# Hybrid decoder step: other places in the order for gated values, decode steps and down tiles

### Which function is being tuned?

```python
def finish_layer(x, ssd_out, att, mla_out_g, w_out, ffn_norm_g, w_gate, w_up, w_down):
    b, t = x.shape[:2]
    mla_out = rmsnorm(att.reshape(b, t, MLA_WIDTH), mla_out_g)
    h = x + jnp.concatenate([ssd_out, mla_out], axis=-1) @ w_out
    n = rmsnorm(h, ffn_norm_g)
    return h + (jax.nn.silu(n @ w_gate) * (n @ w_up)) @ w_down
...
    def update(carry, k, v, mask):          # decode attention, over pages of 128 cached rows
        m, l, acc = carry
        sc = jnp.einsum('bshd,bkhd->bhsk', qf, k.astype(jnp.float32)) * ATTN_SCALE
        m_new = jnp.maximum(m, jnp.max(sc, axis=-1))
        p = jnp.exp(sc - m_new[..., None])
        corr = jnp.exp(m - m_new)
        acc = acc * corr[..., None] + jnp.einsum('bhsk,bkhd->bhsd', p, v.astype(jnp.float32))
        return m_new, l * corr + jnp.sum(p, axis=-1), acc
```

### Which lines change?

In the feed forward VectorE makes the gated values of unit 2 (`products(2)`) ahead of step 3 of the second half's sums, and those of unit 3 ahead of steps 4 to 7; before, unit 2 came behind step 3 and unit 3 behind step 7. ScalarE takes the tanh of units 2 and 3 ahead of the high parts of those sums. In the down projection the decode rows collect in bank 2 instead of 3, and the row tiles go round the bank pairs 6, 0, 4 instead of 4, 6, 0. In the mixing block the last decode row's five TensorE steps stand three chunks later, VectorE makes the low parts of output weights 5 and 7 and scales the attention rows of tile 1 ahead of the decode row's score normalisation, and small operations on ScalarE and GpSimd trade places. No instruction is added or left out apart from one wait (`last_use(3)`).

```diff
@@ -2674,8 +2674,8 @@
 
         att_rstd(0)
         low_parts(0)
+        att_rstd(1)
         weights.low(pool, 4)
-        att_rstd(1)
         weights.low(pool, 6)
         for i in range(NT + 1):
             if i < LAST:
@@ -2707,9 +2707,9 @@
         att_square(0)
         d.rstd(act, NS - 1, 1)
         high_parts(0)
+        att_square(1)
         weights.high(act, 6)
         weights.high(act, 7)
-        att_square(1)
         for i in range(NT + 1):
             R = rows(i)
             if i == 1:
@@ -2788,21 +2788,21 @@
         scale_att(0)
         keep_mix(0, 1)
         weights.low(dve, 3)
+        weights.low(dve, 5)
+        weights.low(dve, 7)
+        scale_att(1)
         d.finish(dve, NS - 1, 1, 1)
-        weights.low(dve, 5)
-        scale_att(1)
-        d.finish(dve, NS - 1, 1, 2)
-        weights.low(dve, 7)
         for j in range(2):
             keep_mix(1, j)
+        d.finish(dve, NS - 1, 1, 2)
+        residual(0)
         d.finish(dve, NS - 1, 1, 3)
         d.finish(dve, NS - 1, 1, 4)
-        residual(0)
         scale_att(2)
         normed(0)
-        d.keep_output(dve, NS - 1)
         for j in range(2):
             keep_mix(2, j)
+        d.keep_output(dve, NS - 1)
         d.merge(dve)
         residual(1)
         dve.wait_ge(d.stored, 32)
@@ -2848,23 +2848,23 @@
                 out(ins, name + "_ready")
 
         def between(i, k):
-            if i == 0 and k == 3:
+            if i == 0 and k == 6:
                 d.max_turned(pe, NS - 1)
-            if i == 0 and k == 6:
+            if i == 1 and k == 0:
                 d.max_spread(pe, NS - 1)
-            if i == 1 and k == 0:
+            if i == 1 and k == 3:
                 d.weigh(pe, NS - 1, 1)
-            if i == 1 and k == 2:
+            if i == 1 and k == 5:
                 d.gather_output(pe, NS - 1)
-            if i == 1 and k == 4:
+            if i == 1 and k == 7:
                 d.up(pe)
             if k == (4 if i == 0 else 2) and i < LAST:
                 turn_ssd(i + 1)
                 turn_att(i + 1)
-            if i == 2 and k == 3:
+            if i == 2 and k == 4:
                 pe.wait_ge(d.S["att_done"], 1)
                 turn_norms(0)
-            if i == 2 and k == 5 or i > 2 and k == 4:
+            if i == 2 and k == 6 or i > 2 and k == 4:
                 turn_norms(i - 1)
 
         def project(i):
@@ -2885,8 +2885,8 @@
                                         stop=(k == KM - 1 and m is mix_lo))
             out(ins, "o_ready")
 
+        turn_ssd(0)
         d.scores_back(pe, NS - 1, NG - 1)
-        turn_ssd(0)
         turn_att(0)
         for i in range(NT + 1):
             project(i)
@@ -3029,7 +3029,7 @@
         return u % 2
 
     def down_bank(n):
-        return (4, 6, 0)[n % 3]
+        return (6, 0, 4)[n % 3]
 
     def rows_free(f, j):
 
@@ -3250,14 +3250,12 @@
         tanh_left(1)
         tanh_right(1)
         high_weights(2)
-        high_turned(1, T1)
-        high_turned(1, T3)
         tanh_left(2)
         tanh_right(2)
-        high_turned(1, T2)
-        high_turned(1, T4)
         tanh_left(3)
         tanh_right(3)
+        for t in (T1, T3, T2, T4):
+            high_turned(1, t)
         for u in range(4, UNITS):
             if not direct(u):
                 keep_p1(u)
@@ -3439,10 +3437,11 @@
         weight_sums(2)
         wait(dve, "s_by_dve", 4)
         dve.wait_ge(up.lo_done, 2)
-        turn_sums(1, (1, 2, 3))
+        turn_sums(1, (1, 2))
         products(2)
+        turn_sums(1, (3,))
+        products(3)
         turn_sums(1, (4, 5, 6, 7))
-        products(3)
         wait(dve, "consts", 1)
         for u in range(4, UNITS):
             if direct(u):
@@ -3466,7 +3465,7 @@
         for i in range(PARTS):
             if i == PARTS - 1:
                 wait(dve, "sample_down", PARTS)
-                out(dve.tensor_scalar(acc_s[:, :], ps[:, 3, :], 1.0, None, ALU.mult), "acc_done")
+                out(dve.tensor_scalar(acc_s[:, :], ps[:, 2, :], 1.0, None, ALU.mult), "acc_done")
             for t in range(NT):
                 add(i, t)
                 if t == 5 and i + 1 < PARTS:
@@ -3583,10 +3582,10 @@
             wait(pe, "wd_loaded", 16 * (i + 1))
             wait(pe, "hid_s_done", i + 1)
             if i == 0:
-                last_use(3)
+                last_use(2)
             for j in range(4):
                 fi, c = j // 2, j % 2
-                ins = pe.matmul(ps[CG * j:CG * (j + 1), 3, :], hid_s[q][:, fi, :], wd_raw[:, fi, c * 512:(c + 1) * 512],
+                ins = pe.matmul(ps[CG * j:CG * (j + 1), 2, :], hid_s[q][:, fi, :], wd_raw[:, fi, c * 512:(c + 1) * 512],
                                 start=(i == 0), stop=(i == PARTS - 1))
             out(ins, "sample_down")
 
@@ -3602,6 +3601,7 @@
                 after(pe, "added", n - 2)
                 if i == PARTS - 1 and t == 2:
                     wait(pe, "acc_done", 1)
+                    last_use(3)
                     for c in range(2):
                         ins = pe.matmul(ps[0:NS, 2 + c, :], sum_s[:, c, :], acc_s[:, :], start=True, stop=True)
                     out(ins, "sample_ready")
```

### Where does the old version spend its time?

How to read it: one execution, slowest core, us unless ns; L and a number is a source line. 1 busy time by engine, 2 the same in 40 slices (tenths; PEclk the granted TensorE clock), 3 DMA queues, 4 the chain that set the end, 5 groups by cost and what they waited for, 6 DMA issues and landing times. The chain is left out here.

```text
span 1911.6 us, 36012 instructions
## 1 busy us (share of the span) xinstructions
PE 1855.1 (97%) x13682; PEld 1555.8 (81%) x13682; DVE 1289.6 (67%) x2197; ACT 715.7 (37%) x1421; POOL 672.5 (35%) x548
## 2 busy tenths in 40 slices
PE   7999999899799999999999899999999999999999
PEld 5997888666587777777777687999999999877776
DVE  5655677777457567656766665968888888555565
ACT  5544444454344444444445222223223233211110
POOL 4663323100146233332334333444545545222221
PEclk9999999899999999999999999999999999999999
DMA  5675221843201244322321312122322322333222
GB/s 188 203 219 157 78 106 62 192 104 104 75 14 23 57 150 104 84 61 60 98 67 35 144 67 78 58 76 70 91 77 67 98 70 70 119 137 139 94 95 98
DMA packets 206261, 186.01 MB, mean 97 GB/s; under 512 B 64409, under 2 KB 179986, under 8 KB 205962
## 3 DMA queue, kind: packets, MB, share of 16 engines
q1 hardware_dynamic: 204906, 182.63, 31.3%
q0 software_dynamic: 144, 1.08, 0.3%
q10 hardware_dynamic: 1040, 0.00, 0.0%
HBM read 139.77 MB, written 43.93 MB: 96 GB/s over the span
## 5 line engine op out<-in xcount | busy, mean ns | idle before, releaser
L2299 POOL TENSOR_TENSOR s_b_latT<-s_b_latT_hi,s_b_latT_lo 128x1024 f32<-128x1024 f32 x64 | 153.8, 2403 | 327.4 <-DVE s_b_latT_lo L2371 327.4
L2398 DVE TENSOR_REDUCE s_b_ssq<-s_b_ksq 128x8 f32<-128x512 f32 x256 | 172.3, 683 | 116.3 <-ACT s_b_ksq L2243 114.5
L2243 ACT ACTIVATE s_b_ksq<-sm_ps 128x512 f32<-128x512 f32 x256 | 152.9, 598 | 205.1 <-PE sm_ps L2491 167.4
L2491 PE MATMUL sm_ps<-s_b_wk_hi,s_b_latT_hi 128*128 128x512 f32 x512 | 207.2, 405 | 5.6 <-ACT s_b_ksq L2243 5.4
L2491 PE MATMUL sm_ps<-s_b_wk_hi,s_b_latT_lo 128*128 128x512 f32 x512 | 200.6, 392 | 0.0
L2491 PE MATMUL sm_ps<-s_b_wk_lo,s_b_latT_hi 128*128 128x512 f32 x512 | 200.1, 391 | 0.0
L3420 DVE TENSOR_TENSOR f_y<-sm_ps,f_y 128x1024 f32<-128x1024 f32 x80 | 97.6, 1223 | 99.5 <-PE sm_ps L3612 99.2
L3612 PE MATMUL sm_ps<-f_wd_hi,f_hid_hi 128*128 128x512 f32 x352 | 140.7, 400 | 0.6 <-DVE f_s L3390 0.6
L3612 PE MATMUL sm_ps<-f_wd_lo,f_hid_hi 128*128 128x512 f32 x352 | 140.6, 399 | 0.0
L3612 PE MATMUL sm_ps<-f_wd_hi,f_hid_lo 128*128 128x512 f32 x352 | 139.2, 395 | 0.0
L3517 PE MATMUL sm_ps<-f_t_hi,f_s_hi 128*128 128x256 f32 (+1 forms) x456 | 129.7, 284 | 0.0
(11 more groups left out here) (483 smaller groups left out, 5081.0 us busy)
## 6 DMA issues: line engine op xcount, KB each, us to landing
p_latn<-in_cache_kv_latent SPq DMA_DIRECT2D x256, 128.0 KB, 2.0
f_hid_raw<-s_hid SPq DMA_DIRECT2D x11, 1032.0 KB, 4.9
f_wd_raw<-in_w_down SPq DMA_DIRECT2D x11, 1024.0 KB
f_a_raw<-in_w_gate SPq DMA_DIRECT2D x21, 512.0 KB, 3.9
f_a_raw<-in_w_up SPq DMA_DIRECT2D x21, 512.0 KB, 4.9
s_hid<-f_ea SPq DMA_DIRECT2D x44, 128.0 KB, 1.7
t_w_raw<-in_w_in SPq DMA_DIRECT2D x8, 640.0 KB, 6.8
t_seg<-s_acs SPq DMA_DIRECT2D x9, 512.0 KB, 5.1
```

Of the source, the lines that this page charges most:

```text
L2243: out(act.activation(ksq[j % 2][:, :], ps[:, 3 + j % 2, :], ACT.Square, scale=QK ** -0.5), "sq_done")
L2299: out(pool.tensor_tensor(out=flat(latT), in0=flat(latT_hi).bitcast(F32), in1=flat(latT_lo).bitcast(F32), op=ALU.add), "sum_done")
L2398: out(dve.tensor_reduce(ssq[p][:, GP * g + j, :], by_head(ksq[j % 2][:, :], NOPE), AXX, ALU.add), "red_done")
L2491: ins = pe.matmul(ps[:, 3 + j % 2, :], l[g % 2][:, c, j, :], w[:, c, :], start=(c == 0 and l is latT_hi and w is wk_hi), stop=(c == 1 and ...
```

### What were the times without the change?

| | |
|---|---|
| time, median of 3 (lowest to highest) | 1913.43 us (1913.05 to 1914.89) |
| the profiled execution: its own time, its span | 1913.33 us, 1911.6 us |
| TensorE (PE) busy | 1855.1 us, 97% of the span |
| VectorE (DVE) busy | 1289.6 us, 67% |
| ScalarE (ACT), GpSimd (POOL) busy | 715.7 us, 672.5 us |
| mean granted TensorE clock | 0.988 of full speed |

### What was expected?

The prediction took TensorE, busy for 97% of the span, to bound the kernel. It summed 6.5 + 2.5 + 1.2 = 10.2 us saved, giving 1903.2 us, range 1899 to 1909, with 0.92 for faster.

### What happened to the run time?

Faster: a run takes 0.51% less time than it did.

The changed kernel takes 1904.46 us (median of 5, 1901.9 to 1906.41) against 1913.05 us (median of 5, 1912.89 to 1914.89). The ratio is 0.9949, with a 95% interval of 0.9939 to 0.996, so it is faster by 0.5%, 7.7 to 11.7 us of 1913.05. The profiled execution took 1901.9 us, with a span of 1900.2 us and a mean granted clock of 0.992. TensorE is busy for 1847.6 us, 7.5 us less than before, with the same 13682 matmuls.

A forecast was written before the change was run, and what follows sets the result against it.

The forecast's parts named there:

- 6.5 us in the feed forward: Feed forward: without TensorE's stop ahead of unit 4, the idle time and the slow matmuls behind it both go, saving 6.5 us.
- 2.5 us in mixing: Mixing: moving the decode row's steps three chunks later cuts TensorE's 2.81 us stop ahead of the turned maxima, saving 2.5 us.
- 1.2 us in the down projection: Start of the down projection: the bank collecting the decode rows costs 1.2 us; the new one is read earlier, saving that.
- the stop of 3.5 us ahead of unit 4: Feed forward: TensorE stands 3.5 us because VectorE reads unit 2's gate only after four sums; this wait should go.
- 3.0 us of half clock behind it: Feed forward: unit 4's 84 matmuls take 12.94 us against unit 6's 9.94 us; these 3.0 us more should go.
- the four sums that stood on VectorE ahead of unit 2's values: Feed forward, VectorE: these take 11.18 us and delay its reading of unit 2's gate; the change leaves two ahead.
- unit 2's bank free about 5 us before TensorE asks for it: Feed forward: with unit 2's values after two sums instead of four, VectorE frees the bank about 5 us before TensorE's need.
- over 5 us that the new place gives the decode row: Mixing: three chunks of 1.4 us each and the transposes give the decode row over 5 us.
- about 3 us that VectorE brings its maxima later: Mixing: two more splits of 1.22 us and a scaling ahead of the maxima make VectorE about 3 us later.

### Why the prediction came out right, and where its account did not

The forecast was 1903.2 us, 10.2 us less, made of 6.5 us in the feed forward, 2.5 us in mixing and 1.2 us in the down projection. Measured were 1904.46 us and a ratio of 0.9949. By stretches of the trace the three places gave 6.5, about 1.5 and 1.9 us, 9.9 us together, and up to 1.6 us more in executions where the clock had fallen in the down projection. The main cause is the feed forward: with its order alone changed the kernel took 1907.56 us against 1913.71 us (0.9965), and the stretch from its first matmul to that of unit 6 fell from 75.33 to 68.80 us.

**The feed forward: right sum, wrong parts.** The prediction added the stop of 3.5 us ahead of unit 4 and 3.0 us of half clock behind it. It blamed the four sums that stood on VectorE ahead of unit 2's values. It counted unit 2's bank free about 5 us before TensorE asks for it; measured were 3.4 us (VectorE's reading ends at 1228.22, unit 4's first matmul starts at 1231.62), mostly because the first two of the four sums take 6.68 of the 11.18 us. What set the old stretch was the chain of VectorE down to unit 3's values, and a good part of that chain was not sums: VectorE stood twice for a tanh that ScalarE had put behind the high parts of the sums. VectorE's timeline of the kernel before shows both waits, 2.46 and 1.49 us:

```profile
1236.12 0.42 DVE L3351 SCALAR_TENSOR_TENSOR f_ea<-f_ea,sm_ps 128x256 f32<-128x256 f32 x1 [2.46 <-ACT f_ea L3211]
...
1244.40 0.42 DVE L3351 SCALAR_TENSOR_TENSOR f_ea<-f_ea,sm_ps 128x256 f32<-128x256 f32 x1 [1.49 <-ACT f_ea L3211]
```

ScalarE's timeline of the kernel before: it stands 14.54 us for the sums, splits two of them, and only then takes the tanh of unit 2, which the kernel after takes at 1217.66.

```profile
1233.69 2.06 ACT L3174 ACTIVATE f_t_hi<-f_t_raw 128x1056 fp32r<-128x1056 f32 x2 [14.54 <-DVE f_t_raw L3294]
1235.65 0.36 ACT L3211 ACTIVATE f_ea<-sm_ps 128x256 f32<-128x256 f32 x1
```

VectorE's timeline of the kernel after: both readings follow sums without a wait, 43.4 us and 47.9 us behind the feed forward's first matmul at 1184.42 (before, 50.3 and 58.6 us behind the one at 1185.80).

```profile
1221.09 6.68 DVE L3292 TENSOR_TENSOR f_t_raw<-f_t_raw,nT_lo 128x1024 f32<-128x1024 f32 x2
1227.80 0.42 DVE L3349 SCALAR_TENSOR_TENSOR f_ea<-f_ea,sm_ps 128x256 f32<-128x256 f32 x1
...
1232.30 0.42 DVE L3349 SCALAR_TENSOR_TENSOR f_ea<-f_ea,sm_ps 128x256 f32<-128x256 f32 x1
```

Step by step: with ScalarE's order alone changed, the stretch fell by 4.1 us (75.33 to 71.24); with unit 2's values moved as well, by 1.6 us more (to 69.65); with unit 3's as well, by 0.85 us (to 68.80). So about five eighths of the gain came from ScalarE's order, which the prediction did not mention. VectorE's new order can't be had without it: in the old order ScalarE splits the sums T1 and T3 ahead of unit 2's tanh, and that split waits for step 3 of the sums, which VectorE would now make only behind unit 2's values (read from the program, not run).

**The half clock was no term of its own.** With the stop filled by 30 matmuls whose results nobody reads, the clock stayed at full speed for the next 48 matmuls, so the clock does fall for TensorE's stop, as forecast (in the kernel before it was 0.50, that is 1.2 GHz, from 1236.60 to 1242.90 us). But the time did not fall (1914.76 against 1913.71 us, ratio 1.0002): TensorE then stood 2.30 us at the fifth product of unit 4, whose bank held unit 3's gate until VectorE read it. In the kernel before it came there just in time, at 1245.21, 0.4 us behind the end of VectorE's reading (1244.40 + 0.42). Two kernels in which the feed forward was as before (one with the down projection's banks changed alone, one with mixing) say the same: there the clock fell for a shorter part of unit 4, TensorE stood 1.02 and 0.75 us at the fifth product instead, and the stretch was 75.33 and 75.41 us, as before. A slow engine ahead of a wait costs nothing as long as the wait ends at the same moment. The forecast of 6.5 us held because the change shortened VectorE's chain to unit 3's values by 10.7 us (58.6 to 47.9 us), more than both terms, so that TensorE never stops. The prediction looked at unit 2's bank alone; that the change freed unit 3's bank in time as well is luck as far as its account goes. With unit 3's values left in their old place the stretch was 69.65 us, 0.85 us short of the sum.

**Mixing: over-sized, by 0.5 to 1 us as the stretches show it.** The prediction counted 2.5 us, from over 5 us that the new place gives the decode row and about 3 us that VectorE brings its maxima later. These two figures by themselves leave a little over 2 us. Measured from the block's first transpose (1053.53 us before, 1053.80 us after), TensorE asks for the maxima 4.9 us later (at 1063.81 before and 1068.98 after, which is the start of the step less its wait) and VectorE has them 3.4 us later (at 1066.56 before and 1070.26 after). So 1.5 us of the stop of 2.81 us are saved and 1.34 us stay. With the mixing order alone changed the kernel took 1910.02 us against 1913.71 us (0.9982, interval 0.9973 to 0.9992), which doesn't settle the size; mixing itself took 130.6 us against 132.1 us at the middle and 132.6 us in the mean of six executions with the old order.

Why VectorE is 3.4 and not 2.9 us later (two splits of 1.22 us and a scaling of 0.48 us) is argued and not shown; the nearest reason is the 0.46 us that the scaling waits for GpSimd. VectorE's and GpSimd's timelines of the kernel after:

```profile
1057.45 4.86 DVE L1458 TENSOR_TENSOR w_lo<-w_raw,w_hi 128x1024 fp32r<-128x1024 f32 x3
1062.77 2.62 DVE L2742 TENSOR_SCALAR m_at<-m_at,m_st_at 128x512 f32<-128x512 f32 x1 [0.46 <-POOL m_st_at L2661]
1067.94 0.43 DVE L2022 TENSOR_TENSOR s_b_ssq<-s_b_ssq,s_b_rs 128x256 f32<-128x256 f32 x1
1069.19 0.43 DVE L2026 TENSOR_TENSOR s_b_sraw<-s_b_sraw,s_b_rs 128x256 f32<-128x256 f32 x1
...
1061.30 1.43 POOL L2661 TENSOR_TENSOR m_st_at<-m_st_at,r_mhalf 128x1 f32<-128x1 f32 x1
1062.69 4.94 POOL L1458 TENSOR_TENSOR w_lo<-w_raw,w_hi 128x1024 fp32r<-128x1024 f32 x2
```

VectorE's operations are longer where GpSimd works: three splits take 4.86 us where one alone took 1.22 us, and the scaling takes 2.62 us where it took 0.48 us. But this isn't new in the kernel after. Before, the score normalisation stood beside GpSimd's splits, and two of its operations, 0.43 us each after, took about 2.5 us (VectorE's timeline of the kernel before):

```profile
1060.09 2.48 DVE L2022 TENSOR_TENSOR s_b_ssq<-s_b_ssq,s_b_rs 128x256 f32<-128x256 f32 x1
1063.39 2.52 DVE L2026 TENSOR_TENSOR s_b_sraw<-s_b_sraw,s_b_rs 128x256 f32<-128x256 f32 x1
```

Summed over the operations up to the maxima, what VectorE loses in this way is about 5.2 us before and 5.5 us after (an estimate that takes 1.22 us for a split alone, 0.48 us for the scaling and 0.43 us for each of the score operations), so the new order moves this loss to other operations and hardly adds to it. The Trainium skill ("SBUF — State Buffer", section "SBUF: two separate sides") says that VectorE and GpSimd share a pair of ports that one instruction holds to its end while the other engine's waits, where VectorE's has two operands in SBUF or uses a two-port mode. The trace agrees in so far as the same VectorE operation with two operands took 2.48 us beside a GpSimd split and 0.43 us with GpSimd idle; no run here changed GpSimd's work alone.

**The down projection: under-sized.** The prediction took the first of two stops, 1.2 us, and left out the second of 0.65 us and the clock. With the banks alone changed the kernel took 1911.19 against 1913.71 us (0.9988, interval 0.9978 to 0.9997), and the stretch from unit 6 to the end fell by 1.9 us, or by 3.5 us against executions in which the half clock followed the stops. The errors of mixing and of the down projection nearly cancelled, which is luck.

### What carries over to other kernels?

When a stop on the bottleneck engine is to be removed, follow the engine that releases it further back: here the release came late less for the work that stood ahead of it than for a third engine's order, and moving four short ScalarE operations (the tanh of two units) ahead of long waits gave 4.1 of 6.5 us. Before a second term such as a slow clock behind the stop is added, look for the next wait behind it; if the engine arrives there just in time, the slow stretch hides that wait and is worth nothing by itself.

### What did the runs show of the hardware?

The same two stops of about 1.2 and 0.6 us at the start of the down projection were followed by TensorE's lower clock in two profiles (first part 24.0 us) and not in four (22.43 us). In mixing a stop of 2.81 us was followed by matmuls 0.23 us apart, the pace of the full clock, while one of 2.30 us in the feed forward was followed by a granted clock of 0.59 over the next 4 us. TensorE's timeline of the kernel before, behind the 2.81 us:

```profile
1066.96 0.39 PE L2883 MATMUL sm_ps<-w_lo,m_mix_hi 128*128 128x512 f32 x1
1067.19 0.39 PE L2883 MATMUL sm_ps<-w_hi,m_mix_lo 128*128 128x512 f32 x1
```

In the kernel with unit 2's values and ScalarE's order changed (mixing as before), the matmuls ahead of the same place all ran at the full pace, TensorE came there sooner and stood 4.59 us, and the matmuls behind the stop were 0.43 us apart, the pace of the half clock (TensorE's timeline):

```profile
1067.15 0.38 PE L2086 MATMUL sm_ps<-ident,s_b_mxp 128*8 128x128 f32 x1 [4.59 <-DVE s_b_mxp L2027]
1067.76 0.63 PE L2883 MATMUL sm_ps<-w_lo,m_mix_hi 128*128 128x512 f32 x1
1068.18 0.63 PE L2883 MATMUL sm_ps<-w_hi,m_mix_lo 128*128 128x512 f32 x1
```

There mixing took 134.45 us, against 132.13 us in the kernel before, where the slow matmuls stood ahead of the stop and the wait covered them. That fits the feed forward's finding, but here it differed between executions of the same mixing block and was not set by an edit.

So the length of a stop alone does not tell what the clock does. The Trainium skill ("TensorE: Matmul & The Clock Gate", "Part 1: The HAM clock gate") says that the gate follows how busy TensorE has been lately and that the number of slow matmuls differs between runs of the same kernel; both agree with these rows.

In the feed forward a VectorE sum over two operands in SBUF took 3.34 us (6.68 us for two) beside GpSimd's splits, and 1.22 us with GpSimd idle.
